# Five changes of stage in a two-layer encoder step: who works first on VectorE and ScalarE, and in what order TensorE opens the next stage

## The chip, the cores and the metric

The kernel runs on one core of a Trainium2 chip. The metric is the device time of one execution in microseconds (us), the median of three runs. A profiled execution gives the trace; its engines are called PE (TensorE matmul), PEld (TensorE weight load), DVE (VectorE), ACT (ScalarE), POOL (GpSimd) and SP (SyncE, which issues most DMAs).

## The reference

Two layers run over 544 tokens (512 of a prompt and 32 of a sample) of width 1024. The sizes of a layer: feed-forward width 2816, input projection to 5 x 512 + 2 x 1024 columns.

```python
h = rmsnorm(x, g0) * (1 + mod1) + mod0
x = x + 0.5 * mod2 * swiglu(h, w_up1, w_down1)          # stage 0: first feed-forward
h = rmsnorm(x, g1) * (1 + mod4) + mod3
z = h @ w_in                                            # stage 1: pool | q | k | v | g | gates
...                                                     # pooling, rotary, retention, group norm
x = x + mod5 * (merged @ w_o)
h = rmsnorm(x, g2) * (1 + mod7) + mod6
x = x + 0.5 * mod8 * swiglu(h, w_up2, w_down2)          # stage 2: second feed-forward
```

After the second layer a last RMSNorm gives the output.

## The kernel before

**Layout.** Everything is kept transposed: 128 features on the partitions, 544 tokens along a row. `x`, `h_hi` and `h_lo` have eight such rows (`KD`). Tokens are worked on in two halves of 272 (`HT`). Each fp32 operand is written as a high part (rounded to fp32r) and a low part (what is left), and each product is three matmuls: high by high, high weight by low `h`, low weight by high `h`. So an accumulation over eight rows is 24 matmuls of 272 columns, and one over the eleven rows of a feed-forward half is 33.

**Weights.** They come in units of at most 2 x 8 x 128 columns into two slots (`raw[0]`, `raw[1]`), by SP's queue, which loads a slot again when the split of the unit before it in that slot is counted in `w_split`. ACT's `split` (L920) rounds `raw` to `w_hi` and counts `w_rounded`. DVE's `split` (L1250) waits for that, subtracts to `w_lo` and counts `w_split`. DVE's `split_second` (L1385) does the same in two halves and counts `second_begun` after the first. PE's `begin_unit` (L483) waits for `w_split`. A unit has two blocks (b = 0, 1), each multiplied with both token halves: four half-units of 48 matmuls in all for two units' first look at a new stage.

**Banks.** `acc` has two pairs of PSUM banks. `take(p)` (L487) waits on `acc_free[p]` until the reader of pair p is through; `done(p)` counts `acc_ready[p]`.

**A change of stage.** The last product of a stage adds into row 7 of `x`, half by half. After half 0 PE runs `column_sum` (L611): ones times the sum of the squares of rows 0 to 6 (which POOL adds up, L424) and times the square of row 7 (ACT, `last_square`, L962), for half 0; then it goes on with half 1. In `turn` DVE first updates row 7 (`half_x`, L1374), then inverts the root that ACT makes (`reciprocal_root`, L1332), then scales the rows (`make_h`, L1338). ACT rounds each row to `h_hi` (`round_h`, L946); the low part of an even row is DVE's (L1364), of an odd row POOL's (`odd_h`, L408). PE follows the rows as they come (`unit_half(..., follow=True)`, L514: six matmuls a row).

There are five such changes: from feed-forward 1 to the middle stage in both layers, from the middle stage to feed-forward 2 in both, and from layer 0 to layer 1. In the two feed-forward stages PE opens with four half-units in this order: unit 0 half 0 (following), unit 1 half 0, unit 0 half 1 (following), unit 1 half 1 (L656 to L663). The middle stage is a list written out by hand (`MID`, L66), walked by PE, ACT, DVE and SP each in its own `middle`. Its first step, `("pool", 0)`, follows the rows with half 0 and at once with half 1 (L751 to L755); the step `("qk", 0)` comes after. The first low part of the new stage (`split(0)` on DVE) stands at the end of the old stage's loop, ahead of `half_x` (L1474). ACT rounds the second unit between rows 5 and 6 of the first half (L984) or, into the middle stage, between rows 3 and 4 of the second (L1194).

Of the kernel before, what the change touches and what calls it, by code (L numbers as in the profile page):

```python
# [65 lines left out]
MID = (("pool", 0), ("w", 0), ("qk", 0), ("tail", 0), ("w", 1), ("win", 0), ("qk", 1), ("sc", 0), ("w", 0), ("win", 1),  # L66
# [14 lines left out]
for step_ in MID:  # L81
    if step_[0] in ("qk", "v", "pool", "map", "g"):
        SLOTS[step_] = len(SLOTS) % 2
# [30 lines left out]
def trunk_kernel(nc, x_prompt, x_sample, c_prompt, c_sample, cache_pool, state_ret, w_ada, b_ada,  # L114
# [4 lines left out]
    with ctx:  # L119
# [8 lines left out]
        h_hi, h_lo = sb("h_hi", [KD, T], F32R), sb("h_lo", [KD, T], F32R)  # L128
# [17 lines left out]
        prod = sb("prod", [2, 2, HT])  # L146

# [151 lines left out]
        def _(sp):  # L299
# [47 lines left out]
            def layer_loads(layer):  # L347
# [12 lines left out]
                for kind, n in MID:  # L360
                    slot = SLOTS.get((kind, n))
                    if kind == "qk":
# [113 lines left out]
        def _(pe):  # L476
# [17 lines left out]
            def product(out, ws, xs, nk, ready=None):  # L494
# [19 lines left out]
            def unit_half(p, hf, bank, follow=False, second=False):  # L514
# [14 lines left out]
                else:  # L529
                    for b in range(2):  # L530
                        if second and b:
                            begin_unit()
                        last = product(acc[:, 2 * bank + b, 0:HT], lambda a, kk: w[a][:, b, kk, :],
                                       parts(h_hi, h_lo, hf), KD)
                done(bank, last)

            layers_begun = [0]

            def high_then_low(out, ws, xs, nk):
# [8 lines left out]
            def block_unit(p, place=None, between=None, early=False):  # L548
# [6 lines left out]
                for hf in range(2):  # L555
                    take(hf)
                    for b in range(2):
                        last = (high_then_low if early and not hf and not b else product)(acc[:, 2 * hf + b, 0:HT], lambda a, kk: w[a][:, b, kk, :],
                                       parts(h_hi, h_lo, hf), KD)
# [51 lines left out]
            def column_sum(part, *hfs):  # L611

                src = (sq_sum, square_of(KD - 1))[part]
                if part == 0:
# [36 lines left out]

            def ffn(todo):
                for half in range(2):
                    place = half * (2 * HK + KD) - 4
                    for n in range(HK):
                        if half == 0 and n == 0:  # L656
                            begin_unit()
                            unit_half(0, 0, 0, follow=True)
                            pe.wait_ge(second_begun, seconds.at(1))
                            seconds.step()  # L660
                            unit_half(1, 0, 1, second=True)
                            unit_half(0, 1, 0, follow=True)
# [6 lines left out]
                    for n in range(KD):  # L669
# [78 lines left out]
            def middle():  # L748
                for kind, n in MID:
                    slot = SLOTS.get((kind, n))  # L750
                    if (kind, n) == MID[0]:  # L751
                        begin_unit()
                        seconds.step()
                        unit_half(slot, 0, 0, follow=True)
                        unit_half(slot, 1, 1, follow=True)  # L755
                    elif kind in ("qk", "g", "pool"):
                        block_unit(slot, between=INNER.get((kind, n)))
                    if kind == "pool":
                        pf_full = pair1.at(1)
                    elif kind == "tail":  # L760
                        tails.step()
                        pe.wait_ge(acc_free[1], pf_full)
# [130 lines left out]
        def _(act):  # L893
# [73 lines left out]
            def turn(s, first=False):  # L967
# [44 lines left out]
            def ffn(s, last_stage):  # L1012
# [3 lines left out]
                for half in range(2):  # L1016
# [18 lines left out]
                    for n in range(KD - half):  # L1035
                        down_steps(n, n % 2, half == 1)
# [5 lines left out]
            def middle():  # L1042
# [39 lines left out]

                for kind, n in MID:
                    if kind in ("w", "w_map", "hi", "hi_side"):
                        split(n, W_COLS[kind])
                    if kind == "qk":
                        for hf in range(2):
                            wait_group(hf)
                            z = tmp[:, hf, :].rearrange("p (a t) -> p a t", a=2)
                            act.activation(z[64:128], acc[0:64, 2 * hf:2 * hf + 2, 0:HT], ACT.Copy)  # L1090
                            act.activation(z[0:64], acc[64:128, 2 * hf:2 * hf + 2, 0:HT], ACT.Copy)\
                                .then_inc(swapped, 1)
# [10 lines left out]
                    elif kind == "pool":  # L1103
                        act.wait_ge(halo_ready, pf_t.at(1))
                        for hf in range(2):
                            wait_group(hf)
                            if hf == 0:
                                act.activation(pf[:, :, HALO:HALO + HT], pair_banks(0), ACT.Copy)\
                                    .then_inc(acc_free[0], 1)
                                inner(kind, n)  # L1110
                            else:
                                act.activation(pf[:, :, HALO + HT:HALO + TP], acc[:, 2:4, 0:TP - HT], ACT.Copy)
                                act.activation(pf[:, :, S0:PW], acc[:, 2:4, TP - HT:HT], ACT.Copy)\
                                    .then_inc(acc_free[1], 1)
# [67 lines left out]
            for layer in range(DEPTH):  # L1182
# [36 lines left out]
        def _(dve):  # L1219
# [175 lines left out]
            def turn(s, before=None):  # L1395
# [43 lines left out]
            def ffn(s, todo, last_stage):  # L1439
# [12 lines left out]
                for half in range(2):  # L1452
# [97 lines left out]
            def middle(layer):  # L1550
                for kind, n in MID:
# [181 lines left out]
```

## Time and profile before

| | us |
|---|---|
| runs of the kernel before | 2469.05, 2470.28, 2470.87 |
| their median | 2470.28 |
| the profiled execution | 2468.64 |
| its span, first to last instruction | 2466.5 |
| PE busy in the span | 2400.9 (97%) |
| DVE busy | 1428.8 (58%) |
| ACT busy | 661.4 (27%) |
| mean granted clock of TensorE, share of full | 0.992 |

The profiled execution is 2.1 us longer than its span and 1.6 us under the median. A matmul's duration in the trace holds its way through the array, so matmuls that follow one another overlap: the step from one start to the next is what counts, not the duration. A number in brackets at the end of a line of the timeline is how long the engine had been idle and what released it.

### The profile page before, as it was taken

How to read it: one execution, taken by the hardware profiler on the slowest of the kernel's cores; microseconds unless marked ns; L12 is line 12 of the kernel's file. 1: busy time of each engine (PE TensorE's matmuls, PEld its weight loads, DVE VectorE, ACT ScalarE, POOL GpSimd, SP SyncE). 2: the span in 40 equal slices, each digit the busy share in tenths (PEclk: the TensorE clock that was granted, in tenths of full speed). 3: DMA queues.
4: the chain of work that ended last, by engine and by line, in shares of the span. 5: the costliest groups of instructions: out<-in, count | busy, mean ns of one | idle time of the engine just before them, and what ended most of it. 6: DMA issues, size and time to landing. Idle time of an engine off the chain costs nothing.

```text
span 2466.5 us, 41665 instructions
## 1 busy us (share of the span) xinstructions
PE 2400.9 (97%) x18493; PEld 2330.7 (94%) x18493; DVE 1428.8 (58%) x2330; ACT 661.4 (27%) x918; POOL 230.3 (9%) x242
## 2 busy tenths in 40 slices
PE   7999999899999899999999999999999998999998
PEld 2999999899999899999989999998889998999997
DVE  2786885553744678673368778736454446333333
ACT  2321122433422422122242112124332224211222
POOL 1210110200100211000021101011010011000001
PEclk9999999999999999999999999999999999999999
DMA  8455563221223355552245455432122333223322
GB/s 271 133 167 159 166 178 99 85 71 42 82 86 86 94 166 158 156 145 75 76 124 171 149 165 178 133 108 69 41 68 78 95 95 86 81 71 111 90 64 68
DMA packets 401153, 279.95 MB, mean 114 GB/s; under 512 B 10090, under 2 KB 379218, under 8 KB 400846
## 3 DMA queue, kind: packets, MB, share of 16 engines
q1 hardware_dynamic: 379027, 204.73, 28.9%
q0 software_dynamic: 18432, 67.12, 8.4%
q10 hardware_dynamic: 3515, 5.45, 0.6%
q8 instruction: 145, 2.38, 0.4%
q14 instruction: 34, 0.28, 0.0%
HBM read 273.86 MB, written 3.40 MB: 112 GB/s over the span
## 4 chain that ended last, share of the span: by engine, by line
PE 91%; DVE 4%; ACT 3%; DMA 1%; issue 1%; SPq 0%; POOL 0%; DVEq 0%; ACTq 0%
PE acc L501 81%; PE acc L854 4%; DVE tmp L1342 1%; ACT h_hi L953 1%; DVE rstd L1335 1%; PE acc L526 1%; PE ps_sum L718 1%; ACT w_hi L924 1%; PE ps_sum L744 1%; DMA ada_raw<-in_w_ada 1%; ACT tmp L959 0%; PE ps_mod L582 0%; PE ps_mod L599 0%; PE ps_mod L725 0%; DVE h_lo L1364 0%
## 5 line engine op out<-in xcount | busy, mean ns | idle before, releaser
L501 PE MATMUL acc<-h_hi,w_hi 128*128 128x272 f32 x3632 | 1049.8, 289 | 0.3 <-ACT prod L1130 0.3
L501 PE MATMUL acc<-h_lo,w_hi 128*128 128x272 f32 x3632 | 1046.5, 288 | 0.0
L501 PE MATMUL acc<-h_hi,w_lo 128*128 128x272 f32 x3632 | 1045.2, 288 | 0.0
L501 PEld LDWEIGHTS acc<-h_hi,w_hi 128*128 128x128 f32 x3632 | 684.4, 188 | 1.9 <-issue 0.9
L501 PEld LDWEIGHTS acc<-h_lo,w_hi 128*128 128x128 f32 x3632 | 684.0, 188 | 0.4
L501 PEld LDWEIGHTS acc<-h_hi,w_lo 128*128 128x128 f32 x3632 | 682.8, 188 | 0.0
L1253 DVE TENSOR_TENSOR w_lo<-raw,w_hi 128x2048 fp32r<-128x2048 f32 (+3 forms) x218 | 413.9, 1899 | 269.1 <-ACT w_hi L924 267.8
L924 ACT ACTIVATE w_hi<-raw 128x2048 fp32r<-128x2048 f32 (+2 forms) x224 | 360.5, 1609 | 325.0 <-PE acc L501 216.4
L501 PE MATMUL acc<-u_lo,w_hi 128*128 128x272 f32 x1408 | 405.6, 288 | 0.0
L501 PE MATMUL acc<-u_hi,w_lo 128*128 128x272 f32 x1408 | 404.7, 287 | 0.0
L501 PE MATMUL acc<-u_hi,w_hi 128*128 128x272 f32 x1408 | 404.2, 287 | 0.0
L1275 DVE SCALAR_TENSOR_TENSOR ada_acc<-ada_raw,c_by,ada_acc 128x512 f32<-128x512 f32 x448 | 307.6, 746 | 0.3
L1015 ACT ACTIVATE acted<-acc 128x272 f32<-128x272 f32 x176 | 69.9, 397 | 790.9 <-PE acc L501 782.4
L501 PEld LDWEIGHTS acc<-u_hi,w_hi 128*128 128x128 f32 x1408 | 265.5, 189 | 0.2
L501 PEld LDWEIGHTS acc<-u_hi,w_lo 128*128 128x128 f32 x1408 | 265.0, 188 | 0.0
L501 PEld LDWEIGHTS acc<-u_lo,w_hi 128*128 128x128 f32 x1408 | 264.6, 188 | 0.2
L1443 DVE TENSOR_TENSOR prod<-acted,acc 128x272 f32<-128x272 f32 x176 | 76.8, 436 | 312.9 <-ACT acted L1015 306.2
L1420 DVE SCALAR_TENSOR_TENSOR x<-acc,coef,x 128x272 f32<-128x272 f32 (+2 forms) x270 | 93.1, 400 | 213.9 <-PE acc L501 183.3
L461 POOL DMA_DIRECT2D ada_raw<-in_w_ada x128 | 92.6, 724 | 726.2 <-DVE ada_acc L1275 713.5
L936 ACT ACTIVATE prod<-x 128x544 f32<-128x544 f32 (+1 forms) x62 | 37.7, 613 | 220.6 <-issue 113.3
L424 POOL TENSOR_TENSOR tmp<-prod 128x544 f32<-128x544 f32 x7 | 10.2, 1462 | 923.3 <-ACT prod L936 923.3
L526 PE MATMUL acc<-h_hi,w_hi 128*128 128x272 f32 x192 | 64.2, 334 | 24.5 <-DVE h_lo L1364 15.6
(201 smaller groups left out, 2423.8 us busy)
## 6 DMA issues: line engine op xcount, KB each, us to landing
raw<-in_w_up SPq DMA_DIRECT2D x176, 512.0 KB, 5.1
ada_raw<-in_w_ada POOLq DMA_DIRECT2D x128, 512.0 KB, 3.9
raw<-in_w_in SPq DMA_DIRECT2D x72, 512.0 KB, 4.6
raw<-in_w_down SPq DMA_DIRECT2D x64, 384.0 KB, 4.2
raw<-in_w_down SPq DMA_DIRECT2D x64, 320.0 KB, 3.4
raw<-in_w_o SPq DMA_DIRECT2D x32, 256.0 KB, 2.9
ada_raw<-in_w_ada SPq DMA_DIRECT2D x10, 512.0 KB, 6.4
raw<-in_w_pool_out SPq DMA_DIRECT2D x16, 256.0 KB, 2.8
```

What stands on the lines that cost most here:

```text
L461: pool.dma_start(ada_raw[slot][:, :, :], ada_source(l, c, kp)).then_inc(ada_landed[slot], 16)
L501: last = mm(out, ws(a, kk), xs(b, kk), start=(kk == 0 and n == 0), stop=(kk == nk - 1 and n == 2))
L526: last = mm(acc[:, 2 * bank + b, 0:HT], w[c][:, b, kk, :], (h_hi, h_lo)[d][:, kk, cols(hf)], start=(kk == 0 and n == 0), stop=(kk == KD - ...
L718: pe.matmul(ps_sum[:, 0, b * P:TP], v[:, b, own], masked[:, MASKED[b]:MASKED[b + 1]], start=(b == 0), stop=(b == JB - 1))
L854: last = mm(acc[:, 2 * b + hf, 0:HT], w[c][:, kk, b * P:(b + 1) * P], (m_hi, m_lo)[d][:, kk, cols(hf)], start=(kk == 0 and n == 0), stop=( ...
L924: act.activation(w_hi[p][:, 0:n], raw[p][:, 0:n], ACT.Copy).then_inc(w_rounded, 1)
L936: act.activation(square_of(n)[:, a:b], x[:, n, a:b], ACT.Square).then_inc(x_squared, 1)
L1015: act.activation(acted[:, p, 0, :], acc[:, 2 * p, 0:HT], ACT.Silu).then_inc(acted_ok, 1)
L1253: dve.tensor_tensor(w_lo[p][:, 0:n], raw[p][:, 0:n], f(w_hi[p][:, 0:n]), ALU.subtract).then_inc(w_split, 1)
L1275: last = dve.scalar_tensor_tensor(to[:, g, :], ada_raw[slot][:, e, :], by, to[:, g, :], ALU.mult, ALU.add)
L1420: last = dve.scalar_tensor_tensor(x[:, n, c:c + b - a], acc[:, 2 * p + hf, a:b], coef[:, s, 2, n, g:g + 1], x[:, n, c:c + b - a], ALU.mult ...
L1443: dve.tensor_tensor(prod[:, p, 0, :], acted[:, p, 0, :], acc[:, 2 * p + 1, 0:HT], ALU.mult).then_inc(acc_free[p], 1)
```

## The change

1. At the end of a feed-forward (not the last one) ACT rounds the new stage's first unit before it squares row 6, and DVE no longer subtracts it at that place but in `turn`, behind `half_x(0)`.
2. In the last product of a feed-forward PE goes straight on with half 1 and runs the column sums inside it: half 0 of rows 0 to 6 ahead of row 2 of the product, half 0 of row 7 ahead of row 3, half 1 of rows 0 to 6 ahead of row 6.
3. ACT rounds the second unit behind all eight rows of the first half and behind the root of the second; `split_second` on DVE comes behind the second reciprocal, at all five changes. PE opens the second unit on `w_rounded` alone: its first block runs high by high and high by low (16 matmuls), waits for `second_begun`, then runs the low part (8).
4. The middle stage opens as a feed-forward does: the new step `("open", 0)` takes the first two units, pool 0 and q/k 0, through the four half-units. ACT copies the pool banks and swaps the halves of q and k (`swap`), DVE turns them (`rope`), in an order of their own; `swap` writes `acted`, not `tmp`.
5. ACT runs one Silu on a spare tile, `warm`, at the end of the turns into a feed-forward.
6. `h_hi` and `h_lo` are moved by unused columns ahead of, between and behind them (160, 128 and 224 bytes a partition).

```diff
-MID = (("pool", 0), ("w", 0), ("qk", 0), ("tail", 0), ("w", 1), ("win", 0), ("qk", 1), ("sc", 0), ("w", 0), ("win", 1),
+MID = (("open", 0), ("tail", 0), ("w", 1), ("win", 0), ("qk", 1), ("sc", 0), ("w", 0), ("win", 1),
...
-        h_hi, h_lo = sb("h_hi", [KD, T], F32R), sb("h_lo", [KD, T], F32R)
+        sb("before_h_hi", [40])
+        h_hi = sb("h_hi", [KD, T], F32R)
+        sb("before_h_lo", [32])
+        h_lo = sb("h_lo", [KD, T], F32R)
+        sb("behind_h", [56])
...
+        warm = sb("warm", [64])
...
# PE
+                    if kk in inside:
+                        inside[kk]()
...
+                        if second and b == 0:
+                            pe.wait_ge(w_rounded, unit.at(1))
+                            form = second_opens
...
+            def second_opens(out, ws, xs, nk):
+                seconds.step()
+                return high_then_low(out, ws, xs, nk, lambda: pe.wait_ge(second_begun, seconds.at()))
...
+            def open_stage():
+                begin_unit()
+                unit_half(0, 0, 0, follow=True)
+                unit_half(1, 0, 1, second=True)
+                unit_half(0, 1, 0, follow=True)
...
                             last = product(acc[:, 2 * (n % 2) + hf, 0:HT], lambda a, kk: w[a][:, kk, :],
                                            parts(u_hi, u_lo, hf), HK,
-                                           u_first + hf if n == 0 else None)
+                                           u_first + hf if n == 0 else None,
+                                           {2: lambda: column_sum(0, 0), 3: lambda: column_sum(1, 0),
+                                            6: lambda: column_sum(0, 1, again=True)}
+                                           if half and n == KD - 1 and hf else {})
                             if half and n == KD - 1 and hf == 0:
                                 done(1, last)
-                                column_sum(0, 0, 1)
-                                column_sum(1, 0)
...
-                    if (kind, n) == MID[0]:
-                        begin_unit()
-                        seconds.step()
-                        unit_half(slot, 0, 0, follow=True)
-                        unit_half(slot, 1, 1, follow=True)
+                    if kind == "open":
+                        open_stage()
+                        pf_full = 0, pair0.at(1)
+                        unit_half(1, 1, 1)
...
# ACT
                     round_h(s, q)
-                    if q == 5 and s != 1 and not first:
-                        split(1)
                 if not first:
                     norm_root(1)
+                    split(1)
+                if s != 1:
+                    act.activation(warm[:, 0:1], eps, ACT.Silu)
...
+                        if half and n == KD - 2 and not last_stage:
+                            wait_group(0)
+                            split(0, SLOT)
+                            square(n, (acc_free[0], pair0.at(1)))
+                            continue
                         down_steps(n, n % 2, half == 1)
...
+                    if kind == "open":
+                        for later in range(KD, 2 * KD):
+                            round_h(1, later)
+                            if later == KD + 2:
+                                act.wait_ge(halo_ready, pf_t.at(1))
+                                pool_half(0, 0)
+                        swap(0, 1)
+                        pool_half(1, 0)
+                        split(0)
+                        swap(1, 1)
...
-                for n in range(KD, 2 * KD):
-                    round_h(1, n)
-                    if n == KD + 3:
-                        split(1)
# DVE
                 if before is not None:
                     half_x(0, before)
+                if before in (0, 2):
+                    split(0)
                 reciprocal_root(0)
...
-                if s != 1 and before is not None:
-                    split_second()
                 if before is not None:
                     reciprocal_root(1)
+                    split_second()
...
-                        if not (half == 1 and last_stage and n >= KD - 2):
+                        if not (half == 1 and n == KD - 2):
                             split((half + 1 + n) % 2, W_DOWN if n + 2 < KD else SLOT)
...
+                    if kind == "open":
+                        halo(0)
+                        make_h(1, 1)
+                        pair0.step(2)
+                        if layer == 0:
+                            dve.wait_ge(const_in, 16)
+                        rope(0, 0, 1)
+                        split(0)
+                        rope(0, 1, 1)
...
-                make_h(1, 1, lambda q: split_second() if q == KD + 4 else None)
```

## Rows read from the trace of the kernel before

**Rows 1.** Chain that ended last: start, us, unbroken matmuls.

```profile
718.32 24.17 PE acc L854 x192
...
869.95 72.20 PE acc L501 x576
```

**Rows 2.** Timeline, feed-forward 1 into the middle stage, layer 0, then layer 1.

```profile
458.01 1.08 PE L622 MATMUL ps_sum<-tmp,const 128*128 128x272 f32 x4
...
462.63 1.85 DVE L1335 RECIPROCAL rstd<-rstd 128x272 f32<-128x272 f32 x1 [2.22 <-ACT rstd L943]
...
472.46 1.85 DVE L1335 RECIPROCAL rstd<-rstd 128x272 f32<-128x272 f32 x1 [0.96 <-ACT rstd L943]
...
476.75 0.41 PE L526 MATMUL acc<-h_hi,w_hi 128*128 128x272 f32 x1 [2.75 <-DVE h_lo L1364]
...
500.56 0.60 PE L766 MATMUL ps_misc<-const,pf 128*15 128x128 f32 x4
...
1655.70 1.08 PE L622 MATMUL ps_sum<-tmp,const 128*128 128x272 f32 x4
...
1699.17 0.60 PE L766 MATMUL ps_misc<-const,pf 128*15 128x128 f32 x4
```

**Rows 3.** Timeline, layer 0 into layer 1.

```profile
1246.25 2.29 DVE L1253 TENSOR_TENSOR w_lo<-raw,w_hi 128x2048 fp32r<-128x2048 f32 x1 [2.58 <-ACT w_hi L924]
...
1246.56 1.08 PE L622 MATMUL ps_sum<-tmp,const 128*128 128x272 f32 x4
...
1258.00 1.90 ACT L924 ACTIVATE w_hi<-raw 128x2048 fp32r<-128x2048 f32 x1
...
1265.47 1.72 DVE L1342 SCALAR_TENSOR_TENSOR tmp<-x,coef,rstd 128x240 f32<-128x240 f32 x6
...
1268.67 1.28 ACT L1015 ACT_TABLE_LOAD   x1
...
1278.04 0.29 PE L501 MATMUL acc<-h_hi,w_hi 128*128 128x272 f32 x1
```

**Rows 4.** Timeline, end of the last feed-forward.

```profile
2442.85 1.08 PE L622 MATMUL ps_sum<-tmp,const 128*128 128x272 f32 x4
...
2443.05 0.50 DVE L1380 SCALAR_TENSOR_TENSOR x<-acc,coef,x 128x272 f32<-128x272 f32 x1 [3.09 <-PE acc L501]
...
2444.20 0.73 PE L622 MATMUL ps_sum<-prod,const 128*128 128x272 f32 x2 [0.28 <-ACT prod L936]
...
2445.49 1.85 DVE L1335 RECIPROCAL rstd<-rstd 128x272 f32<-128x272 f32 x1 [1.94 <-ACT rstd L943]
```

**Rows 5.** Timeline, middle stage into feed-forward 2, both layers.

```profile
850.65 1.11 PE L622 MATMUL ps_sum<-prod,const 128*128 128x272 f32 x2
...
857.21 1.72 DVE L1342 SCALAR_TENSOR_TENSOR tmp<-x,coef,rstd 128x240 f32<-128x240 f32 x6
...
2048.96 1.11 PE L622 MATMUL ps_sum<-prod,const 128*128 128x272 f32 x2
...
2056.18 1.72 DVE L1342 SCALAR_TENSOR_TENSOR tmp<-x,coef,rstd 128x240 f32<-128x240 f32 x6
```

**Rows 6.** Timeline, rotary step of q/k 0 on ACT and DVE, first half.

```profile
494.75 0.62 ACT L1090 ACTIVATE tmp<-acc 64x544 f32<-64x544 f32 x1 [3.83 <-PE acc L501]
...
497.91 0.43 DVE L1566 TENSOR_TENSOR k<-k,tmp 128x272 f32<-128x272 f32 x1
```

**Rows 7.** Page, costliest groups: busy us, mean ns of one, idle before.

```profile
L501 PE MATMUL acc<-h_hi,w_hi 128*128 128x272 f32 x3632 | 1049.8, 289 | 0.3 <-ACT prod L1130 0.3
```

**Rows 8.** Timeline of DVE, feed-forward 1: first and last of seven down units.

```profile
203.96 1.03 DVE L1420 SCALAR_TENSOR_TENSOR x<-acc,coef,x 128x272 f32<-128x272 f32 x3 [2.35 <-PE acc L501]
...
253.28 1.03 DVE L1420 SCALAR_TENSOR_TENSOR x<-acc,coef,x 128x272 f32<-128x272 f32 x3 [1.25 <-PE acc L501]
```

**Rows 9.** Windows: start:end, length, busy of the five engines, granted clock, DMA.

```profile
476.70:481.00 4.30, 4.25 (x20) 4.02 (x21) 3.70 (x10) 4.30 (x11) 2.21 (x2) 0.60 0.02 4
...
1246.00:1284.00 38.00, 33.14 (x239) 30.62 (x238) 30.35 (x54) 20.48 (x47) 9.67 (x11) 1.00 0.32 98
```

More of the change, by code:

```diff
@@ L80 @@
 SLOTS = {}
-for step_ in MID:
+for step_ in (("pool", 0), ("qk", 0)) + MID:
     if step_[0] in ("qk", "v", "pool", "map", "g"):
@@ L492, in done, with product @@
                 pairs[p].step()
-            def product(out, ws, xs, nk, ready=None):
+            def product(out, ws, xs, nk, ready=None, inside={}):
                 for kk in range(nk):
+                    if kk in inside:
+                        inside[kk]()
                     if ready is not None and kk in (0, nk - 1):
@@ L532, in unit_half, with high_then_low @@
                             begin_unit()
[L533 to L534 removed]
+                        form = product
+                        if second and b == 0:
+                            pe.wait_ge(w_rounded, unit.at(1))
+                            form = second_opens
+                        last = form(acc[:, 2 * bank + b, 0:HT], lambda a, kk: w[a][:, b, kk, :],
+                                    parts(h_hi, h_lo, hf), KD)
                 done(bank, last)
+            def second_opens(out, ws, xs, nk):
+                seconds.step()
+                return high_then_low(out, ws, xs, nk, lambda: pe.wait_ge(second_begun, seconds.at()))
             layers_begun = [0]
[L539 removed]
+            def high_then_low(out, ws, xs, nk, low_part):
                 for n, (a, b) in enumerate(((0, 0), (0, 1), (1, 0))):
                     if n == 2:
[L543 removed]
+                        low_part()
                     for kk in range(nk):
@@ L557, in block_unit @@
                     for b in range(2):
-                        last = (high_then_low if early and not hf and not b else product)(acc[:, 2 * hf + b, 0:HT], lambda a, kk: w[a][:, b, kk, :],
-                                       parts(h_hi, h_lo, hf), KD)
+                        operands = (acc[:, 2 * hf + b, 0:HT], lambda a, kk: w[a][:, b, kk, :],
+                                    parts(h_hi, h_lo, hf), KD)
+                        if early and not hf and not b:
+                            last = high_then_low(*operands, begin_unit)
+                        else:
+                            last = product(*operands)
                     done(hf, last)
@@ L609, in turn_rows, with column_sum @@
                 last.then_inc(rows_turned, 1)
-            def column_sum(part, *hfs):
+            def column_sum(part, *hfs, again=False):
                 src = (sq_sum, square_of(KD - 1))[part]
-                if part == 0:
+                if again:
+                    pass
+                elif part == 0:
                     added.step(KD - 2)
@@ L1087, in middle @@
                         for hf in range(2):
[L1088 to L1092, printed above, removed]
+                            swap(hf, hf)
                             if hf == 0:
@@ L1550, in middle, with rope, halo @@
             def middle(layer):
-                for kind, n in MID:
+                def rope(n, hf, p):
+                    swap_t.step()
+                    dve.wait_ge(swapped, swap_t.at())
+                    z = acted[:, hf, :, :]
+                    for a, (dst, scale) in enumerate(((q, 1.0), (k, DK ** -0.5))):
+                        step(dve.scalar_tensor_tensor(dst[:, n, cols(hf)], acc[:, 2 * p + a, 0:HT], scale,
+                                                      cos[:, cols(hf)], ALU.mult, ALU.mult))
+                        step(dve.scalar_tensor_tensor(z[:, a], z[:, a], scale, sin[:, cols(hf)],
+                                                      ALU.mult, ALU.mult))
+                    settled()
+                    for a, dst in enumerate((q, k)):
+                        last = dve.tensor_tensor(dst[:, n, cols(hf)], dst[:, n, cols(hf)], z[:, a], ALU.add)
+                    last.then_inc(acc_free[p], 1)
+                    pairs[p].step()
+                def halo(n):
+                    step(dve.memset(pf[:, :, 0:HALO], 0.0))
+                    cache = cache_t[:, :].rearrange("p (l t g) -> p l g t", l=DEPTH, g=GROUPS)
+                    for b in range(2):
+                        last = dve.tensor_copy(pf[:, b, HALO + TP:S0], cache[:, layer, 2 * n + b, :])
+                    last.then_inc(halo_ready, 1)
+                for kind, n in MID:
+                    if kind == "open":
+                        halo(0)
[6 more added lines that the diff above has]
+                        rope(0, 1, 1)
                     if kind in ("w", "w_map", "lo", "lo_side"):
@@ L1575, in middle @@
                     elif kind == "pool":
-                        if n:
-                            tails.step()
-                            dve.wait_ge(tails_t, tails.at())
-                        step(dve.memset(pf[:, :, 0:HALO], 0.0))
-                        cache = cache_t[:, :].rearrange("p (l t g) -> p l g t", l=DEPTH, g=GROUPS)
-                        for b in range(2):
-                            last = dve.tensor_copy(pf[:, b, HALO + TP:S0], cache[:, layer, 2 * n + b, :])
-                        last.then_inc(halo_ready, 1)
+                        tails.step()
+                        dve.wait_ge(tails_t, tails.at())
+                        halo(n)
                         for p in range(2):
```

53 lines of the change are left out of this document (21 added, 32 removed).

## The prediction

> **What bounds the kernel now.** I read the page first: PE is busy 97% of the span, and the chain of what ended last runs through PE's products almost everywhere. So the time is the count of matmuls times their step, plus what PE stands still or runs slowly. The chain gives the step: 576 matmuls in 72.20 us, 125.35 ns each [rows 1]. PE's list of waits then says where it stands still: nearly all on rows of h and on column sums, so at the changes of stage. There I went into the timeline and took each change from the end of the last product's half 0 (the start of the first column sum, t = 0 below) to the end of the fourth half-unit of the new stage.
>
> Into the middle stage that is 458.01 to 500.56, 42.55 us, and in layer 1 1655.70 to 1699.17, 43.47 us [rows 2]. The 33 + 192 matmuls inside need 28.2 us at 125.35 ns and the column sums about 1.5 more, so some 13 us are lost at each. Between the layers the span 1246.56 to 1278.04 plus a last half-unit of 6.0 makes 37.5 us [rows 3], 8 lost, with the same 225 matmuls. The middle stage loses more because PE follows the rows with both halves one after the other: the second half's rows can't start before the second reciprocal (472.46), and PE waits 2.75 us for the first of them [rows 2].
>
> **Part 1 and 2: x ahead of the low part, the sums inside the product.** Three changes end in a feed-forward that is not the last. Before, DVE subtracts the new unit for 2.29 us from 1246.25, that is across t = 0, and `half_x` comes behind it; PE waits for the square [rows 3]. After: `half_x` at t = 0.20 for 0.50, as in the last feed-forward, where no subtraction stands in the way [rows 4]. Then the subtraction, 2.29, to t = 2.9 (following DVE instructions overlap by some 0.1). The root must be there too: without a subtraction the reciprocal starts 2445.49 - 2442.85 = 2.64 after t = 0 with the sum at 1.35 [rows 4]; now PE reaches that sum after three rows of the product (9 x 0.125 = 1.13) and one sum at 1.49 (0.36 a sum, an estimate: two passes are busy 0.73, half of it the last one's way through the array), so the root allows 2.78. The subtraction is last, by a little: reciprocal at 2.9. It was at 462.63 - 458.01 = 4.62 [rows 2]. ACT's rounding ahead of the square of row 6 costs nothing: the sum of rows 0 to 6 is now wanted 0.75 later, and POOL's addition, which starts 1.9 later for it, ends before; if it did not, PE would wait for it us for us. PE has the half done at 33 x 0.125 + 3 x 0.36 = 5.2 and then waits for the first row, some 1.5 us (an estimate); the first unit then runs at the pace of the rows, as before.
>
> **Part 3: the second unit.** From the first reciprocal to the second takes 472.46 - 462.63 = 9.83 us where no rounding stands between the rows [rows 2]; into the middle stage this was so already. So the second reciprocal is at 2.9 + 9.83 = 12.73 and ends at 14.58. ACT rounds the second unit meanwhile, 1.90 [rows 3], to 14.6. PE opens it there (some 0.5 us of wait, since the first unit ends with the rows ahead of that root) and needs 16 high matmuls, 2.0 us, before it asks for the low part, which DVE has half done at 15.9 and whole at 17.0. Hence no wait there, PE is through at 20.7, and DVE starts the second half's rows at 17.0. Behind these two DVE instructions only the rows wait.
>
> Between the layers these rows started at 1265.47, t = 18.9: **1.9 us** won. ACT's table load, 1.28, which stands ahead of the first Silu and so ahead of the freeing of PE's bank [rows 3], goes into the gap that ACT has behind the first half's rows; of it I count 0.5, since DVE's own rows are next in line (bounds 0 and 1.28). Sum 2.4 between the layers.
>
> From the middle stage into feed-forward 2 nothing ahead of the first reciprocal changes (the projection's last block is left as it was). The rows no longer wait for ACT's rounding, so the second root waits for PE's sum of the second half: 850.65 + 1.11, then 0.55 for the root (an estimate), 1.85 for the reciprocal, 2.35 for the two halves of the low part: rows at 856.5, before 857.21 [rows 5]. With the 0.5 of the table that is 1.2 us. In layer 1 the sum ends at 2050.07, the rows start at 2054.85, before 2056.18 [rows 5]: 1.3 + 0.5 = 1.8 us.
>
> **Part 4: the middle stage's opening.** DVE's three small instructions for the pool's edge put the rows at 17.2. Between the layers PE reached the fourth half-unit 12.57 us after them, 1278.04 - 1265.47 [rows 3]; take off the table load of 1.28, and let the pool copy on ACT stand for the Silu there: 11.3, so PE ends the third half-unit at 28.5. Then a new wait: the fourth writes the bank pair that holds q/k 0's first half. ACT swaps it only behind its last row (26.9: POOL and PE need some 1.6 after that), and DVE frees it at the end of the rotary step. Swap and step took from 494.75 to 497.91 + 0.43, 3.6 us [rows 6]. So PE starts at 30.5 instead of 28.5 and ends at 36.5. Queued behind ACT's swap are the second pool copy, the next unit's rounding and through it DVE's `split(0)`, some 5 us of work that PE asks for at 36.5: covered. SP's loads keep their order, and each slot is loaded long before.
>
> So 42.55 and 43.47 become 36.5: **6.0 and 7.0 us**, 13.0 together.
>
> **End.** In the last feed-forward the half resumes at 2444.20 + 0.36 = 2444.56 instead of t = 0; now three sums of 0.36 stand inside: 1.71 - 1.08 = 0.6 us [rows 4].
>
> **Part 6: the shift of h.** The trace does not show it. 3 x 3632 matmuls stream h from SBUF [rows 7]. The nearest rows are those that stream other tiles: u takes (253.28 - 203.96) / 6 / 66 = 124.5 ns [rows 8], the merged tile m 24.17 / 192 = 125.9 [rows 1]. If h ran like u it would be 0.8 ns x 10896 = 9 us less, like m 6 us more. I take nothing: h stands in the middle of the three.
>
> The Trainium skill, "SBUF — State Buffer", section "Who interferes with whom", says that TensorE has SBUF read ports of its own and never waits for another engine. By that rule alone the shift would be worth nothing and the sum would stay as it is; no run here shows a shifted h.
>
> **Sum.** 13.0 + 2.4 + 1.2 + 1.8 + 0.6 = 19.0 us. The start gains nothing: PE follows there without a gap. The profiled execution of 2468.64 becomes 2449.6 (its span 2447.5); the median of 2470.28 stands 1.64 above that execution, so it becomes 2451.3.
>
> **The rivals.**
>
> *The clock falls at the new waits.* After the 2.75 us of waiting the granted clock was 0.60 over 4.3 us [rows 9], between its levels 2.4 and 1.2 GHz; 0.40 x 2 x 4.3 = 3.4 us at the lower, of which half, 1.7, is lost. The new wait of 2.0 us is shorter, and between the layers, where PE loses 8 us in pieces, it stayed at 1.00 over the 38 us [rows 9]. If the clock falls behind it in both layers and behind the 1.5 us ahead of the first rows at all three changes, that costs 5 x 1.7 = 8.5: 2460.
>
> The Trainium skill, "TensorE: Matmul & The Clock Gate", section "Why this matters for your kernels", warns that pauses of TensorE inside a kernel bring its clock down to the lower level. [...]
>
> *The rows set the pace.* What is won ahead of the second half's rows is given back, because ACT and DVE make them at a fixed rate. Then only the new order of the half-units and the end count: 13.0 + 0.6, 2456.7. Against it: the rows themselves start earlier by the same amount.
>
> *The shift makes h as quick as u.* 2451 - 9 = 2442. Nothing in the rows but u's own pace speaks for it.
>
> *Slower.* The shift puts h where PE reads it worse. It decides from 23.9 us / 10896 = 2.2 ns a matmul (the 19.0 won and the 4.9 beyond which a change counts); at 2.5 ns it gives 2478. The three tiles lie only 1.4 ns apart, so I give it little. That the change does nothing, the waits moving along to 2470, would ask that the rotary step frees its bank 6 us later than worked out in both layers.
>
> **How the numbers follow.** My forecast 0.60; the clock 0.10; the rows' pace 0.12; h like u 0.08; no change 0.05; slower 0.05. The prediction is the forecast's time. The range 2440 to 2462 takes in the three middle rivals and the shift's bounds up to 9 us less and 6 more; outside lie the last two and the tails. About 0.2%, 4.9 us, is what a measurement can tell from no change: faster than 2465.3 in the first four cases, 0.90; within it 0.05; slower 0.05.
>
> **What would show it.** Half 0's square before PE asks for it and no wait of PE between the two halves; first reciprocal 2.9 us behind t = 0; no rounding between rows; the second unit opened behind ACT's rounding with at most 0.6 us of wait; no table load between rows 10 and 11; into the middle stage some 36.5 us to the tail's transposes with about 2 us of wait on DVE's k. Wrong it would be if the clock falls where it did not before, if the step of the matmuls on h moves away from 125.35 ns, or if the swap comes much later than ACT's last row.

## The result, and the profile after

The changed kernel takes 2438.03 us (median of 4, 2436.24 to 2441.14) beside 2469.66 for the kernel before on the same chip: ratio 0.9875, 95% interval 0.9858 to 0.9892, some 31 us faster. Forecast were 19.0. Its profiled execution, the fastest of the four, took 2436.24 us, with a span of 2434.2. Every median and ratio below is of fast runs alone (e5, e12 and e14 ran once): one run of e6 (6358.89 us) and one of the kernel before beside it (5246.08) took more than twice as long as their neighbours, for a reason that the runs don't show, and are left out.

Where the time came from. The chain of what ended last, the rows that answer to [rows 1] (start, us, unbroken matmuls):

```profile
79.67 71.59 PE acc L511 x576
707.71 24.17 PE acc L881 x192
```

The first such row of the kernel before, and the page of the kernel after with the count of matmuls on `h` (one of three lines of the same count, for high by high):

```profile
80.49 72.21 PE acc L501 x576
```

```profile
L511 PE MATMUL acc<-h_hi,w_hi 128*128 128x272 f32 x3584 | 1033.0, 288 | 4.0 <-DVE k L1611 3.7
```

576 matmuls on `h` take 71.59 us, 124.29 ns each, where they took 72.21, 125.36 each; those on the merged tile are where they were. 0.62 us in 576 over the 3 x 3584 = 10,752 matmuls on `h` counted at L511 is 11.6 us: most of what the forecast missed. (Over all matmuls on `h` at that line that follow one another without a wait, the mean step falls from 125.44 to 124.32 ns, which is 12.0 us; on `u` it stays at 124.5.)

The changes of stage. DVE's timeline, feed-forward 1 into the middle stage, layer 0 (answers to [rows 2]; half 0 of the last product ends about 455.14):

```profile
455.33 0.50 DVE L1426 SCALAR_TENSOR_TENSOR x<-acc,coef,x 128x272 f32<-128x272 f32 x1 [3.09 <-PE acc L511]
455.75 2.28 DVE L1299 TENSOR_TENSOR w_lo<-raw,w_hi 128x2048 fp32r<-128x2048 f32 x1
457.95 1.85 DVE L1381 RECIPROCAL rstd<-rstd 128x272 f32<-128x272 f32 x1
...
467.76 1.85 DVE L1381 RECIPROCAL rstd<-rstd 128x272 f32<-128x272 f32 x1 [0.97 <-ACT rstd L970]
469.65 1.23 DVE L1435 TENSOR_TENSOR w_lo<-raw,w_hi 128x1024 fp32r<-128x1024 f32 x1
...
472.10 1.71 DVE L1388 SCALAR_TENSOR_TENSOR tmp<-x,coef,rstd 128x240 f32<-128x240 f32 x6
```

PE's timeline of the same stretch:

```profile
469.68 0.49 PE L564 MATMUL acc<-h_hi,w_hi 128*128 128x272 f32 x2 [0.39 <-ACT w_hi L951]
...
484.95 0.39 PE L511 MATMUL acc<-h_hi,w_hi 128*128 128x272 f32 x1 [1.89 <-DVE k L1611]
...
491.06 0.60 PE L793 MATMUL ps_misc<-const,pf 128*15 128x128 f32 x4
```

The rows show the forecast's steps one by one: `half_x` 0.2 us behind the product's half 0, the subtraction behind it, the reciprocal 2.8 us behind it, the second one 9.8 later, the second unit opened with 0.39 us of wait, the rows at 17.0 (forecast 17.2), 1.89 us of wait on DVE's `k` (forecast 2.0), and the tails at 35.9 (forecast 36.5, before 42.55).

Between the layers, ACT's timeline, where the table load now stands behind the rounding (before: between the rows, [rows 3]):

```profile
1244.70 1.90 ACT L951 ACTIVATE w_hi<-raw 128x2048 fp32r<-128x2048 f32 x1
1246.62 1.28 ACT L1015 ACT_TABLE_LOAD   x1
```

PE's list of waits after (us in total, times, longest):

```profile
PE acc L536 <- DVE h_lo L1410: 11.0, 6, 2.8
...
PE acc L511 <- DVE k L1611: 4.6, 4, 1.9
```

PE still stands longest on the first rows of `h`, 2.8 us into feed-forward 2, which the change leaves as it was; the wait on `k` is new.

For all comparisons below one measure serves: from the first of the last 66 matmuls on `u` before a change of stage to the first instruction of PE behind the fourth half-unit; into feed-forward 2 from the first matmul on `h`, because what stands ahead of it swings by up to 1.5 us between executions (the last 48 matmuls ahead of it on the merged tile, and what follows them up to the first on `h`, take from 13.6 to 15.0 us). It is worked out from the starts of PE's instructions in the traces (us; * is explained behind e11):

| kernel | ff 1 to middle, layer 0 | layer 1 | layer 0 to 1 | middle to ff 2, layer 0 | layer 1 |
|---|---|---|---|---|---|
| before | 46.68 | 47.60 | 41.61 | 29.35 | 29.35 |
| after | 40.06 | 40.02 | 38.54 | 28.20 | 27.79 |
| e1, without the shift | 41.32* | 41.51* | 38.95 | 28.19 | 28.19 |
| e6, old opening | 46.02 | 44.74 | 38.92 | 28.19 | 28.18 |
| e7, low part first | 43.07* | 41.44 | 40.40 | 28.15 | 28.21 |
| e8, no warm Silu | 41.39* | 41.53* | 39.46 | 28.74 | 28.76 |
| e9, rounding between rows | 42.13* | 41.83* | 39.49 | 28.79 | 28.77 |
| e10, bank freed early | 38.50 | 38.47 | 38.88 | 28.20 | 28.18 |
| e11, changed again | 40.04 | 41.55* | 38.92 | 28.19 | 28.18 |

The granted clock is part of these numbers. Over the first two columns' stretches it was 0.96 and 0.93 in the kernel before and 1.00 in both after, so of the 6.6 and 7.6 us won there a part is clock: the old opening's waits were followed by stretches at the lower level, one in layer 0 and two in layer 1, and the new one's were not in this execution. With that one stretch more layer 1 took longer than layer 0 before.

The end came out the other way: from the first of the last 66 matmuls on `u` to the last instruction it took 27.82 us before and 28.38 after. DVE is 0.3 earlier there, but the last transposes ran at the lower clock. Windows of before and after around them (start:end and length; busy us and instructions of PE, PEld, DVE, ACT and POOL; then the granted clock, and share and GB/s of the DMA):

```profile
2458.20:2462.00 3.80, 3.02 (x24) 2.43 (x24) 0.02 (x1) 2.05 (x2) 0.00 (x0) 1.00 0.55 218
```

```profile
2425.00:2429.00 4.00, 3.89 (x19) 3.73 (x20) 0.05 (x1) 1.21 (x2) 0.00 (x0) 0.51 0.36 141
```

### The profile page after: what moved, and what is told of

It reads as the page before. It is cut to its first block, busy times and chain, and to the rows that moved or that the text cites. A ratio compares the mean times of both kernels' runs of the same rounds, so it can differ in the third digit from the quotient of the medians.

```text
span 2434.2 us, 41673 instructions
## 1 busy us (share of the span) xinstructions
PE 2380.8 (98%) x18493; PEld 2313.7 (95%) x18493; DVE 1425.2 (59%) x2330; ACT 662.9 (27%) x922; POOL 227.2 (9%) x242
## 4 chain that ended last, share of the span: by engine, by line
PE 91%; DVE 5%; ACT 1%; DMA 1%; issue 0%; SPq 0%; POOL 0%; DVEq 0%; ACTq 0%
PE acc L511 81%; PE acc L881 4%; DVE tmp L1388 2%; PE acc L536 1%; DVE rstd L1381 1%; PE ps_sum L746 1%; DVE h_lo L1410 1%; PE ps_sum L772 1%; DMA ada_raw<-in_w_ada 1%; PE acc L564 0%; PE ps_mod L605 0%; PE ps_mod L622 0%; PE ps_mod L753 0%; PE ps_misc L715 0%; DMA more_raw<-in_w_ada 0%
## 5 line engine op out<-in xcount | busy, mean ns | idle before, releaser
L511 PE MATMUL acc<-h_hi,w_hi 128*128 128x272 f32 x3584 | 1033.0, 288 | 4.0 <-DVE k L1611 3.7
L511 PE MATMUL acc<-h_lo,w_hi 128*128 128x272 f32 x3584 | 1029.0, 287 | 0.0
L511 PE MATMUL acc<-h_hi,w_lo 128*128 128x272 f32 x3584 | 1028.3, 287 | 0.0
L511 PEld LDWEIGHTS acc<-h_hi,w_hi 128*128 128x128 f32 x3584 | 674.4, 188 | 5.8 <-DVE k L1611 4.2
L511 PEld LDWEIGHTS acc<-h_lo,w_hi 128*128 128x128 f32 x3584 | 674.3, 188 | 0.4
L511 PEld LDWEIGHTS acc<-h_hi,w_lo 128*128 128x128 f32 x3584 | 674.4, 188 | 0.0
L511 PE MATMUL acc<-u_hi,w_hi 128*128 128x272 f32 x1408 | 406.8, 289 | 0.0
L511 PE MATMUL acc<-u_hi,w_lo 128*128 128x272 f32 x1408 | 405.3, 288 | 0.0
L511 PE MATMUL acc<-u_lo,w_hi 128*128 128x272 f32 x1408 | 403.7, 287 | 0.0
L511 PEld LDWEIGHTS acc<-u_hi,w_hi 128*128 128x128 f32 x1408 | 265.2, 188 | 0.5
L511 PEld LDWEIGHTS acc<-u_lo,w_hi 128*128 128x128 f32 x1408 | 265.1, 188 | 0.5
L511 PEld LDWEIGHTS acc<-u_hi,w_lo 128*128 128x128 f32 x1408 | 264.7, 188 | 0.0
L1290 DVE TENSOR_TENSOR u_lo<-prod,u_hi 128x272 fp32r<-128x272 f32 x176 | 78.5, 446 | 6.1
```

The lines of the kernel that those rows point to most:

```text
L1290: dve.tensor_tensor(lo, src, f(hi), ALU.subtract).then_inc(done, 1)
```

## The experiments

### Is it the shift? e1 and e2

e1 takes the three pads out of the changed kernel, e2 puts them alone into the kernel before:

```diff
-        sb("before_h_hi", [40])
-        sb("before_h_lo", [32])
-        sb("behind_h", [56])
```

> The changed kernel with h_hi and h_lo at their old addresses. Theory A (the shift of h is what shortened the step of the matmuls on h; the rest is worth what I forecast, 19 us): the chain shows 576 matmuls on h in about 72.2 us instead of 71.59, and the time is near 2449.5, 0.9917 of before. Theory B (the step fell for another reason, the new order of the work or what stands beside it, and the shift is worth nothing, as I priced it): the step stays at 124.3 ns and the time at 2438, 0.987.

> The kernel before with the three unused columns alone. Theory A: 576 matmuls on h in 71.6 us, the other steps as before, 10896 x 1.06 ns = 11.6 us less: 2458, 0.9953 of before. Theory B: 72.2 us and 2470, 1.000. If both the shift and the order act on the step, something between.

e1: 2451.33 us, ratio 0.9928 [0.9915, 0.9940]. e2: 2459.71, ratio 0.9960 [0.9948, 0.9973]. The chain of e1, and then of e2:

```profile
80.02 72.21 PE acc L507 x576
```

```profile
79.41 71.59 PE acc L505 x576
```

Theory A to the hundredth: with the pads 71.59, without 72.21, whichever order of work stands around them. Theory B has fallen. e2's time gives the shift 9.9 us with an interval of 6.7 to 12.8, which holds the 11.6. The rest of the change without the shift stands at 2451.33, where the forecast, which had the shift at nothing, put the whole: 2451.3. That the two agree so closely is luck: e1 won some 16 to 18 us, not 19.0, from a kernel before that was faster beside it (2467.66) than the 2470.28 of the forecast.

### What in the shift? e3, e4, e12, e13, e14 and the map e5

Five kernels differ in the pads alone (e13 has e10's edit too); the places are h_hi's and h_lo's shift against the weights, in bytes.

> The changed kernel with h_hi and h_lo both moved by 160 bytes, no pad between them, the rest at the same addresses as in the changed kernel. If what counts is where a row begins within 64 bytes (32 of 64 in the changed kernel, 0 before), the step stays at 124.3 ns and the time at 2438. If what counts is that h_hi and h_lo lie differently to each other, within 512 bytes, it goes back to 125.35 and 2449.5.

> The changed kernel with h_hi moved by 192 and h_lo by 320 bytes: rows begin again at a multiple of 64 bytes, but the two tiles lie 128 bytes apart within 512, as in the changed kernel. If the place within 64 bytes counts, the step goes back to 125.35 ns and the time to 2449.5; if the distance of the two tiles, or their distance from the weights within 512, counts, it stays at 124.3 and 2438.

> The changed kernel, and behind its last feed-forward 316 more products of 24 matmuls that stream u_hi and u_lo (272 columns each, rows 2176 bytes apart, two weight tiles, as a product on h does) while no other engine works; what they write is not used. The place of the high rows against the weights within 64 bytes is 0, 16, 32 or 48, the place of the low rows 0 to 496 behind them in steps of 16; 60 more products move the low weights. Theory A1 (the step depends on the addresses of the tiles alone, whoever else works): the four places already run show their steps again, 125.4 for 0 and 0, 124.3 for 32 and 128, 125.5 for 32 and 0, 125.6 for 0 and 128, and the map says which other places are as short. Theory A2 (the shift moved h away from what another engine or a DMA uses at the same time): the step is the same at every place.

> The changed kernel with h_lo moved by 256 bytes more (384 instead of 128 behind h_hi within 512), all later tiles by 512. In the map each column stands a second time 256 bytes further on. If that holds in the kernel, 576 matmuls on h again take 71.6 us; if only the tiles' places within 512 bytes decide, something else, as 72.2 to 72.4 at the three other places.

> The kernel of e10 with h_hi at its old address and h_lo moved by 192 bytes: 0 and 192, the lowest of the map's places that multiples of 32 bytes allow, 124.06 ns against 124.79 at the changed kernel's. Theory A1 (the map, taken with the other engines at rest, holds in the kernel): 576 matmuls on h in 71.5 us or less, and 2433 to 2436. Theory A3 (the map shows that addresses set the step, but in the kernel the blocks on either side and the order of rows change the pattern, as at 0 and 128): anything from 71.6 to 72.5, up to 2446.

> The changed kernel with h_hi moved by 160 and h_lo by 352 bytes: 32 and 192, the highest of the map's places that multiples of 32 bytes allow, 126.0 ns. Theory A1: 576 matmuls on h in 72.6 us, some 2450 to 2455. Theory A3: anything from 71.6 to 72.5.

The core of e5, behind the last feed-forward; each call streams 24 matmuls on `u_hi` and `u_lo`. Over the whole map DVE, ACT and POOL have no work but for DVE's and ACT's last steps on row 7 and the first half in its first 4 us:

```diff
+            for place in range(0, 64, 16):
+                for gap in range(0, 512, 16):
+                    streamed(place, gap)
+                    streamed(place + 64, gap)
```

A place is timed as the mean of two calls 64 bytes apart, as the second token half of a row begins 64 bytes further on within 256 (272 columns of 4 bytes). e5's timeline at the borders of two places (0 and 0 from 2418.03 to 2424.05, 0 and 192 from 2490.18 to 2496.14):

```profile
2418.03 0.29 PE L912 MATMUL ps_misc<-u_hi,w_hi 128*128 128x272 f32 x1
...
2424.05 0.29 PE L912 MATMUL ps_misc<-u_hi,w_hi 128*128 128x272 f32 x1
...
2490.18 0.29 PE L912 MATMUL ps_misc<-u_hi,w_hi 128*128 128x272 f32 x1
...
2496.14 0.29 PE L912 MATMUL ps_misc<-u_hi,w_hi 128*128 128x272 f32 x1
```

6.02 us for 48 at the one place, 5.955 at the other: 125.4 and 124.1 ns. Over all 128 places the step goes from 123.9 to 126.5, and each place repeats 256 bytes of gap further on (within 0.02 ns, but at gap 0 against 256 within 0.5). Of the two calls alone the step goes further, from 123.2 to 128.0. The 60 products that move the low weights in steps of 32 bytes, with the streamed tiles' place fixed, give 125.1 to 126.2 at 0 and 0 and 124.6 to 125.7 at 32 and 128: where the weights lie counts too. The kernel beside the map, the kernel's from the first x576 row of each chain:

| shift of h_hi, h_lo | place, gap | kernel, us for 576 | kernel, ns | map, ns | time, us |
|---|---|---|---|---|---|
| 0, 0 (e1) | 0, 0 | 72.21 | 125.36 | 125.4 | 2451.33 |
| 160, 288 (after) | 32, 128 | 71.59 | 124.29 | 124.8 | 2438.03 |
| 160, 160 (e3) | 32, 0 | 72.27 | 125.47 | 125.4 | 2449.50 |
| 192, 320 (e4) | 0, 128 | 72.36 | 125.62 | 124.8 | 2450.66 |
| 160, 544 (e12) | 32, 384 | 71.59 | 124.29 | 124.8 | 2438.58, one run |
| 0, 192 (e13) | 0, 192 | 71.75 | 124.57 | 124.1 | 2435.68, with e10's edit |
| 160, 352 (e14) | 32, 192 | 72.64 | 126.11 | 126.0 | 2457.32, one run |

The chains of e12, and of e14:

```profile
78.49 71.59 PE acc L511 x576
```

```profile
79.20 72.64 PE acc L511 x576
```

Neither guess of e3 and e4 holds: not the place within 64 bytes alone (e3 has the changed kernel's), not the gap alone (e4 has it). A2 has fallen: the step depends on the places with the other engines at rest. The period of 256 bytes holds in the kernel (e12). A1 holds in part: of the six distinct places the map's worst is the kernel's worst (e14 came at the 72.6 that A1 gave) and three agree within 0.1 ns, but two differ by 0.5 and one, 0 and 128, by 0.8 and on the wrong side. e13 missed A1's 71.5 us, with 71.75, which is A3's range: the place that the map has 0.7 ns quicker than the changed kernel's is 0.3 slower in the kernel. So the map shows that addresses set the step, but it can't choose a place for the kernel. Why one place is quicker than another, and what of the kernel's order, weights or other engines makes it differ from the map, stays open. Between the best and the worst place tried lie 1.82 ns a matmul, 19.6 us, about as much as all the rest of the change is worth.

The Trainium skill, "SBUF — State Buffer", section "Who interferes with whom", says that TensorE never waits for another engine. The map is no case against it, since no other engine works there; it doesn't follow from the rule that a tile's place costs nothing.

### The parts of the opening: e6, e7, e8, e9

e6 has the middle stage's old opening in the changed kernel (the list's line; PE, ACT and DVE go back to the old steps with it):

```diff
-MID = (("open", 0), ("tail", 0), ...
+MID = (("pool", 0), ("w", 0), ("qk", 0), ("tail", 0), ...
```

> The changed kernel with the middle stage opened as before: pool 0 with both halves on the rows, then q/k 0, its rounding between rows 3 and 4 of the second half. By my terms the middle stage's entry then keeps only what stands ahead of the first reciprocal, 1.7 of 6.0 and of 7.0 us, so 9.6 us are lost: 2447.6. If the opening is worth nothing and the gain there came from the order ahead of it: 2438.

2449.70 us, ratio 0.9925 [0.9904, 0.9946]. By the table 6.0 and 4.7 us are lost in the two layers (against 40.04 of e11 and 40.02 of after), 10.7 together; 9.6 were worked out. The two layers differ by the clock: over the stretches of 46.02 and 44.74 us it was granted at 0.93 and 0.96, with two stretches at the lower level in the one and one in the other. So part of the old opening's price is the lower clock behind its waits, and which layer gets one stretch more changes between executions: in the kernel before it was layer 1.

e7 has the subtraction ahead of `half_x(0)` again, and ACT's rounding behind the square of row 6; DVE's part of the edit:

```diff
-                if before in (0, 2):
-                    split(0)
...
-                        if not (half == 1 and n == KD - 2):
+                        if not (half == 1 and last_stage and n >= KD - 2):
```

> The changed kernel with the first subtraction of the new stage again in the loop of the old one, ahead of half_x(0), and ACT's rounding behind the square of row 6. By my terms the first reciprocal after a feed-forward goes from 2.9 back to 4.6 us behind the end of half 0, three times: 5.1 us lost, 2443.1. If PE, which now runs half 1 and the sums in one go, hides the subtraction: 2438. If PE stops inside the product for the square: up to 3 x 2.3 more than 2443.

2446.31 us, ratio 0.9913 [0.9897, 0.9928]. By the table 1.5 (between the layers, 40.40 to 38.92), 1.4 and 1.5 us: 4.4 for the 5.1 expected (layer 0's 43.07 has one lower-clock stretch, as the 41.55 of e11 that it is held against). The median says more, but within its interval.

e8 is without the warm Silu:

```diff
-                if s != 1:
-                    act.activation(warm[:, 0:1], eps, ACT.Silu)
```

> The changed kernel without the Silu on a spare tile, so that ACT loads its table again with the first Silu of a feed-forward, between rows 10 and 11. By my terms 0.5 us at each of three changes come back, 1.5: 2439.5 (bounds 2438 and 2441.9, three whole loads of 1.28). If the rows leave ACT no room: the upper end.

2441.42 us (2439.16 to 2442.93), beside 2440.49 for e11 in the same group: too close for the times to tell. By the table 0.54 between the layers and 0.54 and 0.58 into feed-forward 2: the 0.5 that I had counted of a load of 1.28.

e9 rounds the second unit between rows 5 and 6 and subtracts it ahead of the second reciprocal:

```diff
                 for q in (2, 3, 4, 5, 6, 7):
                     round_h(s, q)
+                    if q == 5 and not first:
+                        split(1)
...
-                    split(1)
...
                 if before is not None:
+                    split_second()
                     reciprocal_root(1)
-                    split_second()
```

> The changed kernel with ACT's rounding of the second unit between rows 5 and 6 of the first half again, and its subtraction on DVE ahead of the second reciprocal, at all five changes of stage; PE still opens it with its high products. By my terms 1.9 us are lost where a feed-forward ends (three times) and 0.7 and 1.3 into feed-forward 2: 7.7 us, 2445.7. If the rows of the second half wait for something else: 2438.

2443.99 us, ratio 0.9904 [0.9888, 0.9919]. By the table 0.57 between the layers and 0.6 at both entries into feed-forward 2, and 0.3 to 0.6 into the middle stage (* against *). The expectation was wrong by its own arithmetic: the 1.9 us hold the 1.7 of the reciprocal that comes earlier, which e9 leaves in place. 0.2 at three changes and 0.7 and 1.3 make 2.6, and some 2.7 was measured; but the sum agrees by luck, since the parts were 0.57 for 0.2 between the layers and 0.6 for 1.3 into feed-forward 2 of layer 1.

### The new wait on k, and the clock behind it: e11 and e10

e11 is the changed kernel once more. e10 lets DVE read both banks first at the first half of q/k 0 and free them then (the added lines that do it):

```diff
                     for a, (dst, scale) in enumerate(((q, 1.0), (k, DK ** -0.5))):
...
+                        last = dve.scalar_tensor_tensor(dst[:, n, cols(hf)], acc[:, 2 * p + a, 0:HT], scale,
+                                                        cos[:, cols(hf)], ALU.mult, ALU.mult)
+                    early = n == hf == 0
+                    if early:
+                        last.then_inc(acc_free[p], 1)
...
```

> The changed kernel itself, beside the other kernels of this group: 0.9875 of before, 2438. Its first execution showed no lower clock behind the waits on k; the changed kernel at other places of h did, 1.5 us in 3 of 6 waits. If that falls by chance, this one may show it too, and then A to B, from the first matmul of the last down unit to the end of the fourth half-unit, is 41.5 instead of 40.0.

> The changed kernel, where DVE, at the first half of q/k 0, reads both banks first and frees them then, ahead of the four instructions that need only SBUF. Theory C (the 1.9 us for which PE waits on k behind the third half-unit, and the lower clock that follows it in some executions, are lost time): PE waits 0.4 us there, 1.5 us are won in each layer and up to 1.5 more where the clock would have fallen: 2433.5 to 2435. Theory D (the work is only moved: PE waits for the next subtraction or the tails instead): 2438.

e11: 2440.49 us, ratio 0.9883 [0.9868, 0.9898], 2.5 us over the 2438 expected. e10: 2436.03, ratio 0.9865 [0.9851, 0.9880]. In the same group the four runs of e10 lie at 2435.61 to 2436.75 and those of e11 at 2440.29 to 2440.62. Windows over most of the fourth half-unit of layer 1, first of e11, then of after (columns as above):

```profile
1666.60:1672.50 5.90, 5.67 (x33) 5.67 (x34) 2.47 (x2) 0.91 (x1) 0.00 (x0) 0.71 0.26 74
```

```profile
1665.90:1671.80 5.90, 5.90 (x47) 5.90 (x48) 2.29 (x1) 0.67 (x1) 0.00 (x0) 1.00 0.30 83
```

Behind the same wait of 1.9 us the granted clock is 0.71 in the one execution, a stretch at 1.2 GHz, and 1.00 in the other; the half-unit takes 7.6 us or 6.1. That is the * of the table (with it the half-unit takes 7.4 to 7.6 us, 1.3 to 1.5 more). Over the traces of the eleven kernels here that have this wait (e1, e3, e4, e5, e7 to e9, e11, e12, e14 and after) it happened at 12 of 22 waits. In e10 and e13, PE's timeline shows what is left of the wait (e10):

```profile
483.65 0.39 PE L511 MATMUL acc<-h_hi,w_hi 128*128 128x272 f32 x1 [0.36 <-DVE k L1605]
```

0.36 us for 1.89, 1.5 won in each layer, and the clock fell at none of the four waits. Four are few: at 12 of 22 it would miss four in a row about once in 23. Theory C holds as to the 1.5 us in each layer, D has fallen; e10's time is 1 us over C's 2433.5 to 2435, as e11's is over 2438. e10 is faster than the kernel before, and than the changed kernel run beside it.

## Why the prediction was wrong

The direction and the order of the terms were right; the time lies 13.3 us under the forecast and 2 under its range.

- **Part 6, the step that failed**: "I take nothing: h stands in the middle of the three". It was worth 11.6 us (0.62 us in 576, times 10,752), and the step that moved away from 125.35 ns was one of the prediction's own signs of being wrong. The steps of `u` and `m` were taken as bounds of what a place can do, but each is the step of its own place, and says nothing of the next. The rival "as quick as u" came nearest, with too small a price (9) and too small a chance; but that 124.29 lies near `u`'s 124.5 is chance, since other places gave 124.57 to 126.11.
- **Parts 1 and 2** (first reciprocal 1.7 us earlier): the reciprocal stood 2.8 behind half 0, 2.9 forecast; e7 measures 1.5 a change. The 4.62 that it was taken from holds into the middle stage; between the layers the reciprocal had stood 1250.89 - 1246.56 = 4.3 behind half 0, so 1.5 was all there was.
- **Part 3 and 5**: 2.4 forecast between the layers, 2.7 in e1 at the old step; e7, e9 and e8 price the parts at 1.5, 0.6 and 0.5, which add up to it. Of part 3's 1.9 the reciprocal was to bring 1.7 and the second unit's place 0.2; they brought 1.5 and 0.6. Into feed-forward 2, 1.2 and 1.8 were forecast and 1.16 stands in e1 in both layers: layer 1 was 0.6 too high.
- **Part 4** (6.0 and 7.0): 6.6 and 7.6 in the trace after, some 0.2 of it from the shorter step; 5.4 and 6.1 in e1, where the clock fell. Layer 1's extra 1.0 was the second lower-clock stretch of that one execution, not the layer's: e2, with the same order of work and two stretches in each layer, shows 47.82 and 47.64. The wait on `k` came as worked out, 1.89 for 2.0.
- **End** (0.6 won): 0.55 lost, because the last transposes ran at half the clock; of the other 12 kernels with the sums inside the product (all but e2, and e5 left out) 11 show 28.2 to 28.4, one (e8) 27.35, the only one whose lower-clock stretch there was over as early as in the kernel before: 0.5 won, near the 0.6. Why it comes later or lasts longer in the others is open.
- **The clock rival** was real but smaller than its price: 1.5 us at about every second wait on `k`. **The rows' pace** didn't give the time back: the second half's rows start 2.1 us earlier between the layers (1.9 forecast), and PE keeps it. **Slower** needed 2.2 ns; the worst place tried costs 0.75 over the old one.

The terms without part 6, at e1's readings, make 5.4 + 6.1 + 2.7 + 1.2 + 1.2 - 0.5 = 16.1; e1's ratio gives 17.8 (0.0072 of 2468), with an interval of 14.8 to 21.0, and its medians 16.3.

## What to carry to other kernels

A change of an address is a change of the time: before an order of work is judged, compare the step of the unchanged matmuls (one row of the chain) in both traces, and keep tiles where they were while something else is tried. A term that no row prices isn't nothing; a kernel with that edit alone prices it in one run. A bank is free when its last reader has read it, not when the step is done.

## What the runs showed of the hardware

- While no other engine works, the step of a 272-column matmul lies between 123.9 and 126.5 ns by the place of the streamed tiles (tried in steps of 16 bytes, mean of the two token halves), and it repeats when the gap of the two tiles grows by 256 bytes.
- A wait of 1.9 us is followed by the lower clock at 12 of 22 waits and one of 0.4 at none of 4: the same program shows either, so single executions differ by 1.3 to 1.5 us a wait.
